# One pass of sums for the final norm and the mixer's norm, with the residual scaled behind the mixer's first block

### Which function is being tuned?

```python
def rms_norm(x, g):
    xf = x.astype(jnp.float32)
    y = xf * lax.rsqrt(jnp.mean(xf * xf, axis=-1, keepdims=True) + EPS)   # EPS = 1e-6
    return (y * g.astype(jnp.float32)).astype(x.dtype)

def first_block(x, ...):
    ...
        h = modulate(rms_norm(x, g_ffn2[l]), sh3, sc3)
        x = x + 0.5 * gt3[:, None, :] * swiglu(h, w2_gu[l], w2_down[l])
    return rms_norm(x, g_final)

def second_block(x, ...):
    for l in range(DEPTH):
        h = rms_norm_2(x, mix_norm_pre[l])      # the same formula
        y = hybrid_mixer(h, ...)                # begins with h @ w_in
        x = x + rms_norm_2(y, mix_norm_post[l])
        ...
```

### Which lines change?

The mean square of the mixer's norm is taken from the unscaled `x`: beside the plain squares, a second set of squares of `x * g_final` is summed (`gsum`, and a second column of the matmuls), in the second feed-forward part's last four blocks. From both sums one root and one reciprocal give two sets of four columns: the final norm's factor, and the product of both norms' factors. `prenorm` then starts from the unscaled `x` with the product of the two gains and the second set, spread into bank 5; the first set is spread into bank 7. The scaling of `x` itself stands behind `prenorm`, four tiles ahead of the low half of the `kvc` weights and four behind it. The second round of squares, sums, root, reciprocal and spreading is gone, and so are both rounds' `keep_warm` here.

```diff
         sumsq = sb("sumsq", [P, S])
-        root, rinv = sb("root", [P, NT]), sb("rinv", [P, NT])
+        root, rinv = sb("root", [P, 2 * NT]), sb("rinv", [P, 2 * NT])
+        twosum = sb("twosum", [P, 2 * NT])
+        gfinal2, fgain = sb("gfinal2", [P, 2, 2]), sb("fgain", [P, DT])
         w2 = sb("w2", [P, 2, 2, HD])
...
                 ada_acc = [alloc(t, f"ada_acc{k}", [P, D]) for k in range(2)]
+            with ExitStack() as t:
+                alloc(t, "silu_hole", [P, 4, S])
+                gsquare = [alloc(t, f"gsquare{k}", [P, S]) for k in range(2)]
+                gsum = alloc(t, "gsum", [P, S])
             with ExitStack() as t:
...
         normed_ready, act32_ready, act_ready = sem("normed_ready"), sem("act32_ready"), sem("act_ready")
+        gsq_ready, gsum_step, twosum_ready = sem("gsq_ready"), sem("gsum_step"), sem("twosum_ready")
+        final_ready = sem("final_ready")
         x_ready, mem_hi, mem_ready = sem("x_ready"), sem("mem_hi"), sem("mem_ready")
...
-            def last_block(b, hi, lo, tiles=DT, offset=0):
+            def last_block(b, hi, lo, tiles=DT, offset=0, begin=None):
...
                         if u == 1 and t == tiles - 2:
-                            begin_stats()
+                            (begin or begin_stats)()
                         mm(out, w_hi[k][:, t, cut], hi[:, t, :], t == 0, False)
...
+            def begin_two_stats():
+
+                mm(ps[:, 4, 0:2 * NT], zeros[:, 0:P], ones[:, 0:2 * NT], True, False)
+                pe.wait_ge(sumsq_step, 5 * (norms[0] + 1))
+                add_columns(sumsq)
+                pe.wait_ge(gsum_step, 5)
+                for i in range(NT):
+                    mm(ps[:, 4, NT + i:NT + i + 1], gsum[:, i * P:i * P + P], ones[:, 0:1], False, False)
+
+            def two_stats():
+
+                nn = norms[0]
+                for e in range(2):
+                    pe.wait_ge(sq_ready, DT * nn + DT - 1 + e)
+                    for i in range(NT):
+                        last = mm(ps[:, 4, i:2 * NT:NT], square[e][:, i * P:i * P + P], gfinal2[:, e, :],
+                                  False, e == 1 and i == NT - 1)
+                last.then_inc(ms_ready, 1)
+                pe.wait_ge(rinv_ready, nn + 1)
+                for first, bank, ready in ((NT, 5, rstd_ready), (0, 7, final_ready)):
+                    for i in range(NT):
+                        last = mm(ps[:, bank, i * P:i * P + P],
+                                  rinv[:, first + i:first + i + 1].to_broadcast([P, P]), ident)
+                    last.then_inc(ready, 1)
+                norms[0] += 1
+
             def ada_columns(g):
...
-            def ffn(idx, b0, act_base, offset=0):
+            def ffn(idx, b0, act_base, offset=0, begin=None):
                 src = [(act_hi, act_lo)] * 2
...
                             block_fm(s + q // 2, q % 2, hid, ready, tiles=n, offset=offset)
-                        last_block(2 * s + 3, hid_hi, hid_lo, tiles=n)
+                        last_block(2 * s + 3, hid_hi, hid_lo, tiles=n, begin=begin)
                     g = next(groups, None)
...
             stats(begun=True)
-            ffn(1, AT["ffn2"], 24)
-
-
-            stats(begun=True)
-            stats()
+            ffn(1, AT["ffn2"], 24, begin=begin_two_stats)
+            two_stats()
             block_fm(AT["misc"] // 2, 0, act, (act_ready, 32))
...
-            def ffn(b0, source):
+            def gained_squares(t, source):
+
+                scale = col("g_final", t)
+                if t == 0:
+                    fn(gsum[:], source, ACT.Square, scale=scale).then_inc(gsq_ready, 1)
+                elif t < DT - 2:
+                    if t >= 3:
+                        act.wait_ge(gsum_step, t - 2)
+                    fn(gsquare[t % 2][:], source, ACT.Square, scale=scale).then_inc(gsq_ready, 1)
+
+            def ffn(b0, source, gained=False):
...
                     else:
-                        residual_squares(2 * s, source)
-
-            def residual_squares(b0, source, between=None):
+                        residual_squares(2 * s, source, gained=gained)
+
+            def residual_squares(b0, source, between=None, gained=False):
                 for q in range(4):
...
                             squares(t, source[:, t, :])
+                        if gained:
+                            gained_squares(t, source[:, t, :])
...
             prenorm(mods[:, 48:56], gains[:, 2])
-            ffn(AT["ffn2"], x)
-
-
-            take_root()
-            for t in range(DT):
-                act.wait_ge(x_ready, t + 1)
-                squares(t, x[:, t, :])
-            take_root()
+            ffn(AT["ffn2"], x, gained=True)
+
+
+            act.wait_ge(twosum_ready, 1)
+            fn(root[:], twosum[:], ACT.Sqrt, scale=1.0 / D).then_inc(root_ready, 1)
             prenorm()
...
+            def add_gained(t):
+                if t in (0, DT - 2, DT - 1):
+                    return
+                dve.wait_ge(gsq_ready, t + 1)
+                if t > 1:
+                    dve.wait_ge(gsum_step, t - 1)
+                v.tensor_tensor(gsum[:], gsum[:], gsquare[t % 2][:], ALU.add).then_inc(gsum_step, 1)
+
             def invert(blocks=NT):
...
-            def prenorm(name=None):
+            def prenorm(name=None, gain=None):
...
                         ins = v.scalar_tensor_tensor(out=gained[t % 4], in0=x[:, t, :],
-                                                     scalar=col(name, t), in1=ps[:, 5, :],
+                                                     scalar=col(name, t) if gain is None
+                                                     else gain[:, t:t + 1], in1=ps[:, 5, :],
                                                      op0=ALU.mult, op1=ALU.mult)
...
-            def final_updates(b0, gate, third=2, between=None):
+            def final_updates(b0, gate, third=2, between=None, gained=False):
...
                         add_squares(2 * q + 1)
+                        if gained:
+                            add_gained(2 * q)
+                            add_gained(2 * q + 1)
                     else:
...
-            def ffn(b0, gate, ada=False):
+            def ffn(b0, gate, ada=False, gained=False):
                 offset = 4 if gate is None else 0
...
                     else:
-                        final_updates(2 * s, gate)
+                        final_updates(2 * s, gate, gained=gained)
...
             prenorm()
-            ffn(AT["ffn2"], gains[:, 4])
-
-
-            invert()
+            v.memset(gfinal2[:, :, 0], 1.0)
+            v.tensor_tensor(fgain[:], col("g_final", 0, DT), col("mixpre", 0, DT), ALU.mult)
+            link(v.tensor_tensor(gfinal2[:, :, 1], col("g_final", DT - 2, 2), col("g_final", DT - 2, 2),
+                                 ALU.mult))
+            ffn(AT["ffn2"], gains[:, 4], gained=True)
+
+
+            norms[0] += 1
+            dve.wait_ge(ms_ready, norms[0])
+            link(v.tensor_scalar(twosum[:, 0:NT], ps[:, 4, 0:NT], EPS * D, None, ALU.add))
+            v.scalar_tensor_tensor(out=twosum[:, NT:], in0=twosum[:, 0:NT], scalar=EPS,
+                                   in1=ps[:, 4, NT:2 * NT], op0=ALU.mult,
+                                   op1=ALU.add).then_inc(twosum_ready, 1)
+            dve.wait_ge(root_ready, norms[0])
+            v.reciprocal(rinv[:], root[:]).then_inc(rinv_ready, 1)
+            dve.wait_ge(rstd_ready, norms[0])
+            prenorm("mixpre", fgain)
+            dve.wait_ge(final_ready, 1)
             for t in range(DT):
                 v.scalar_tensor_tensor(out=x[:, t, :], in0=x[:, t, :], scalar=col("g_final", t),
-                                       in1=ps[:, 5, :], op0=ALU.mult,
+                                       in1=ps[:, 7, :], op0=ALU.mult,
                                        op1=ALU.mult).then_inc(x_ready, 1)
-                if t:
-                    add_squares(t - 1)
-            invert()
-            prenorm("mixpre")
+                if t == 3:
+                    lo_next(AT["misc"])
+            dve.wait_ge(x_ready, DT)
             link(v.memset(upad[:, :, 0:3], 0.0))
             b = AT["misc"]
-            lo_next(b)
             dve.wait_ge(block_done, done(b))
...
             v.tensor_scalar(frow[:], ps[:, 1, :], col("gate_bias", 1), None,
```

### What does the profiler show before the change?

One profiled execution on the slowest core, in us unless ns is written; L12 is line 12 of the kernel. 1 busy time (PEld: TensorE's weight loads), 2 busy tenths in 40 slices (PEclk: granted clock), 3 DMA queues, 4 the chain that ended last, 5 costly groups with the idle time before them and its releaser, 6 DMA issues.

```text
span 2396.7 us, 27754 instructions
## 1 busy us (share of the span) xinstructions
PE 2242.6 (94%) x10852; PEld 1812.4 (76%) x10852; DVE 1172.8 (49%) x1886; ACT 761.8 (32%) x1107; POOL 0.2 (0%) x4
## 2 busy tenths in 40 slices
PE   5999999999999998999999898886798999999997
PEld 4788888788876677788888788653288877888886
DVE  6565554544236744433334554664456545333334
ACT  4321212422324642421212323564233333312122
POOL 0000000000000000000000000000000000000000
PEclk9999999999999999999999899787798997999998
DMA  6654552222221122222222123100023111232321
GB/s 268 224 192 178 190 193 88 88 105 90 104 87 42 48 71 88 88 89 104 88 105 101 58 87 133 62 1 0 7 100 122 70 53 53 88 106 88 105 88 71
DMA packets 35314, 234.99 MB, mean 98 GB/s; under 512 B 4347, under 2 KB 4603, under 8 KB 7708
## 3 DMA queue, kind: packets, MB, share of 16 engines
q1 hardware_dynamic: 31968, 227.62, 26.3%
q10 hardware_dynamic: 3260, 6.19, 0.8%
HBM read 229.07 MB, written 4.72 MB: 98 GB/s over the span
## 4 chain that ended last, share of the span: by engine, by line
PE 86%; DVE 7%; ACT 4%; issue 1%; DMA 1%; ACTq 0%; DVEq 0%; SPq 0%
PE ps L447 84%; PE ps L646 2%; DVE w_lo L1286 1%; ACT act_hi L915 1%; ACT w_hi L915 1%; ACT act L915 1%; ACT pt L915 0%; ACT sc L915 0%; DVE x L1337 0%; DVE ada_acc L1416 0%; DVE normed L1335 0%; DVE act L1781 0%; DMA bias_rows<-biasrow 0%; DVE sumsq L1303 0%; DVE act_lo L1317 0%
## 5 line engine op out<-in xcount | busy, mean ns | idle before, releaser
L447 PE MATMUL ps<-act_hi,w_hi 128*128 128x512 f32 x1856 | 737.1, 397 | 39.0 <-DVE w_lo L1286 21.6
L447 PE MATMUL ps<-act_lo,w_hi 128*128 128x512 f32 x1856 | 729.3, 393 | 0.0
L447 PE MATMUL ps<-act_hi,w_lo 128*128 128x512 f32 x1856 | 728.7, 393 | 0.0
L1286 DVE TENSOR_TENSOR w_lo<-raw,w_hi 128x2048 fp32r<-128x2048 f32 x172 | 393.8, 2290 | 117.7 <-ACT w_hi L915 116.3
L915 ACT ACTIVATE w_hi<-raw 128x2048 fp32r<-128x2048 f32 (+1 forms) x188 | 338.5, 1801 | 335.7 <-PE ps L447 331.3
L447 PEld LDWEIGHTS ps<-act_hi,w_hi 128*128 128x128 f32 x1856 | 352.5, 190 | 121.1 <-DVE w_lo L1286 20.8
L447 PEld LDWEIGHTS ps<-act_hi,w_lo 128*128 128x128 f32 x1856 | 352.5, 190 | 75.2
L447 PEld LDWEIGHTS ps<-act_lo,w_hi 128*128 128x128 f32 x1856 | 352.6, 190 | 73.0 <-issue 1.0
L447 PE MATMUL ps<-hid_hi,w_hi 128*128 128x512 f32 x656 | 259.6, 396 | 1.7 <-DVE hid_lo L1536 1.7
L447 PE MATMUL ps<-hid_hi,w_lo 128*128 128x512 f32 x656 | 257.9, 393 | 0.0
L447 PE MATMUL ps<-hid_lo,w_hi 128*128 128x512 f32 x656 | 255.9, 390 | 0.0
(11 more groups left out here) (283 smaller groups left out, 2091.6 us busy)
## 6 DMA issues: line engine op xcount, KB each, us to landing
raw<-in_weights SPq DMA_DIRECT2D x176, 1024.0 KB, 4.9
ada_raw<-in_ada SPq DMA_DIRECT2D x30, 1024.0 KB, 4.9
ada_slot<-in_ada SPq DMA_DIRECT2D x6, 1024.0 KB, 10.9
bias_rows<-biasrow ACTq DMA_DIRECT2D x8, 320.0 KB, 3.4
x<-in_x SPq DMA_DIRECT2D x1, 2048.0 KB, 16.0
table<-bias_rows ACTq DMA_DIRECT2D x1, 2048.0 KB, 8.3
result<-x SPq DMA_DIRECT2D x8, 256.0 KB, 2.0
consts<-in_consts SPq DMA_DIRECT2D x1, 1088.5 KB, 28.9
```

Of the source, the lines that this page charges most:

```text
L447: return nc.tensor.matmul(out, lhsT, rhs, start=start, stop=stop)
L1286: v.tensor_tensor(w_lo[k][:], raw[k][:], w_hi[k][:].bitcast(F32), ALU.subtract).then_inc(split_lo, 1)
```

### How fast was the old version?

| | |
|---|---|
| time, median of 3 executions | 2398.49 us (2398.22 to 2399.71) |
| profiled execution: its own time | 2398.5 us |
| profiled execution: span of the trace | 2396.7 us |
| mean granted TensorE clock | 0.953 of full speed |
| PE busy | 2242.6 us (94%) |
| DVE busy | 1172.8 us (49%) |
| ACT busy | 761.8 us (32%) |
| chain that ended last | PE 86%, DVE 7%, ACT 4%, issue 1%, DMA 1% |

### What did the forecast say?

The prediction took TensorE's wait around the two norms, a chain of operations in series, as the bound. It summed 2398.5 - 14.9 + 0.4 = 2384.0 us, with a range of 2380.5 to 2387.5 us.

### Did it help?

New time over old: 0.998, so close to no change.

The changed kernel takes 2391.35 us in the median of 17 executions (2388.75 to 2406.28), the kernel before on the same chips 2398.4 us (2391.74 to 2401.74). The ratio is 0.998, with a 95% interval of 0.9971 to 0.999: faster, by 7.05 us in the medians, where 14.4 us were forecast, and outside the range of 2380.5 to 2387.5 us.

What follows compares the result with a forecast made beforehand.

Steps and rivals of the forecast that it cites:

- The cut between the norms: Between final norm and mixer's norm: second round leaves the path, first block starts at 1333.4 instead of 1348.3, 14.9 us gained.
- Its small terms: Added on the path at the norms: single-column matmuls over `gsum`, about 0.5 us, and two small VectorE operations, about 0.4 us.
- The scaling ahead of kvc's low half: Mixer's second block: VectorE scales four tiles (2.8 us) first; about 1 us of wait possible, 0.4 us counted as loss.
- the low clock as the first block began: Mixer's first block: clock expected at the same low start as before, 0.50, after a shorter gap.
- The feed-forward part: Last four dense blocks: two more 0.6 us squares delay each split by 1.2 us, within 1.5 us of slack; nothing lost.
- The rival to a slower kernel: Mixer's first two blocks: clock stays at half, adding 19.3 us, about 2403 us; chance 0.02 for slower by over 0.2%.

### Why the kernel gained half of what was forecast

**The main cause.** The change did what was expected between the norms, and the memory layout took back about half of it elsewhere. Its new small tensors, 96 bytes of them ahead of the hidden activations' halves, moved the start of these from offset 448 to offset 32 within 512 bytes. The 1968 matmuls that stream them then start every 234.0 ns and no longer every 229.4 ns (the pitch, a mean), which is 9.2 us over all feed-forward parts and two projections. With the same instructions and the new and larger tensors put at the end of the memory, so that every old tensor kept its byte, the kernel took 2385.7 us (0.995 of before, 0.9933 to 0.9967) in place of 2391.35 us (0.998, 0.9971 to 0.999), and the pitch was that of before. Moving these halves to offset 32 in the unchanged kernel (and what lies behind them by 128 bytes) gave 234.0 ns and 1.0017 of its time (1.0003 to 1.003). Moving them in the changed kernel in the same way, to offset 128, gave 226.8 ns and 2377.05 us. The shift's cost is 9.2 us by the pitch and, between the two layouts of the changed kernel, 5.6 us by the medians. Single executions of one kernel spread over 3 to 18 us, so these two runs don't tell 9.2 from 5.6. The unchanged kernel says more: there the same pitch cost 0.7 to 7.2 us, and a move to offset 0, which by its pitch of 232.7 ns should cost 6.5 us, cost at most 5.5 us. So the time rose by less than the pitch alone would give, and where the rest came back is open.

**The cut between the norms: right, its size 0.8 us too high.** The forecast was that the mixer's first block starts 14.9 us earlier against the end of the feed-forward part, with the sums over the second set of squares counted. From the last update of `x` to the first matmul it was 22.8 us and is 7.8 us, 15.0 us less, in the changed kernel and in the one with the old layout alike. But these sums run ahead of that update. With their 0.9 us the gain is 14.1 us.

**Its small terms.** The sums over the second set of squares were put at 0.5 us; their matmuls took 1.03 us, of which 0.9 us push the next matmul back. The two small VectorE operations were put at 0.4 us and took 0.17 us each with gaps of 0.02 us. Not counted was that the factor is spread at the low clock: these eight matmuls take 2.09 us, and took 1.56 us in the first norm before.

**The scaling ahead of kvc's low half: the size missed, for a reason.** VectorE now scales four tiles of `x` before it makes the low half of the weights of `kvc`, the mixer's second block, and 0.4 us of wait was counted for it. The trace has 1.93 us. The prediction expected the low clock as the first block began, and in this execution it had come back by then (0.93 from 1338 to 1340 us). So the block ran in 11.0 us in place of 13.4 us, and was done before VectorE had scaled four tiles and split the weights. The two cancel: from the last update to the start of the third low half behind the norms it was 49.1 us (1325.50 to 1374.61), and is 34.2 us (1331.60 to 1365.76). With the old layout the clock was still at 0.50 as the block began, the wait was absent, and the same stretch took 34.3 us. In both the net cost was nothing, where 0.4 us were counted.

**The feed-forward part: this step failed.** The prediction put its loss at nothing, and looked only at whether the splits of the weights, delayed by the added squares, still come in time. That held in the changed kernel (at a pace of 8.43 us for a block there was no wait for weights). It misses by 0.1 us for one block with the old layout, and by 0.2 us with the halves at offset 128. What it never asked was where the three new tensors are laid out: that is the term it put at nothing, and it measured 5.6 us by the medians, 9.2 us by the pitch, over all feed-forward parts and two projections. The profiled execution adds up as: last update 6.1 us later, 15.0 us saved up to the third split behind it, 0.6 us lost in the rest, 8.3 us in all. With the old layout the change gained 12.3 us (7.9 to 16.1 us), which takes in the forecast of 14.4 us.

**The rival to a slower kernel** was a clock that stays at half through two blocks. It did not come: the granted clock was 0.93 from 1338 to 1340 us and 1.00 from 1340 to 1354 us.

**The address and the pitch.** The Trainium skill's page "SBUF — State Buffer", section "Operand start alignment", asks of an operand's start only a multiple of the element size, and says of itself: "This is about legality, not speed". All starts used here are such multiples, and the runs show the speed beside it: 226.8 to 234.0 ns for the same matmuls. The Trainium skill's page "TensorE: Matmul & The Clock Gate", section "Wait — 56ns, not 53.3ns?", gives 215.7 ns from start to start at 512 columns and full clock. The dense blocks' matmuls, each with a weight load of its own, didn't average that in any run: the best place of the halves has 226.8 ns, and the measurement decides.

**What stays open.** The rule behind the offsets. The good one, 128, is that of the weights and of `act_hi` and `act_lo`. Whether the absolute offset counts or its distance to the stationary operand's wasn't tried. Open is also why 448 slows the three kinds of matmul differently, and why the convolution's projection had 232.9 ns at 448 and 232.2 ns at 32, where the feed-forward parts had 229.0 and 234.2 ns.

### What carries over to other kernels?

A tensor added early in the layout can change every stage of the kernel that streams a tensor behind it. Put new small tensors behind the large ones, or compare the mean gap between full-clock matmuls, tile by tile, before and after; 5 ns in 229 don't show in the busy shares and cost about half of this change's gain. If such a shift is found, try a few starts of the streamed tensor: here the best of six was 7.2 ns a matmul better than where the change had put it, 14 us for unused bytes.

### What did the runs show that was not expected?

The pitch of back-to-back fp32r matmuls of 512 columns, each with its own weights, changed with where the moving operand starts: over the whole kernel, offsets within 512 bytes of 128, 448, 0, 256, 64 and 32 gave 226.8, 229.4, 232.7, 232.7, 233.3 and 234.0 ns. At 448 the three kinds of matmul differed (231.2 to 231.4, 227.1 to 227.2, 229.6 to 229.7 ns), at all others they were within 0.4 ns. The start alone doesn't set it: in the convolution's projection the mean was 232.9 ns at 448, 232.2 ns at 32 and 226.7 ns at 128. Two kernels with different programs and the same start agreed within 0.2 ns.
